# Routing in three pieces and one scatter a round in the output stage of an eight-core decoder block

### What is the reference?

```
m = sigmoid(gc) * y_conv + sigmoid(ga) * y_attn
x = x + m @ w_o
h = rms_norm(x, g_ffn)
# hier_moe(h): group top-1, then expert top-2 inside the group
g_prob = softmax(hf @ w_rg + b_rg)
p_g, gi = top_k(g_prob, 1)
e_sel = (hf @ w_re + b_re)[gi]
p_e, ei = top_k(softmax(e_sel), 2);  p_e = p_e / sum(p_e)
comb = p_g * p_e                       # weights of the two experts
y = sum over experts of (silu(h Wg) * (h Wu) * weight) Wd
out = rms_norm(x + y)
```

### Which lines change?

Routing gets a third piece. `route_a` (rounds 7, 11, 15, 19) ends where the group one-hot and the selected expert logits are there; the rest of it is the new `route_top`, one round later. `route_b` and ScalarE's part of the routing (`shares`) move from rounds 8, 12, 16 to 9, 13, 17; the last of each follows the last round. The scatters of slots 0 to 7 are issued one a round, in rounds 10 to 17; slots 8 and 9 follow in round 18, slots 10 and 11 in round 19, and slots 12 to 15 in round 20. No arithmetic is changed.

```diff
--- before.py
+++ after.py
@@ -1474,11 +1474,14 @@
                 at_least(e, e_x, 2 * (j - 2))
                 e.tensor_tensor(mT[j % 3][:], x1v[p][:], mcb[p][:], ALU.add).then_inc(g_mT, 1)
 
+            SCATTER = {r: [] for r in range(NS + 5)}
+            for j in range(8):
+                SCATTER[10 + j].append(j)
+            for r, js in ((18, (8, 9)), (19, (10, 11)), (20, (12, 13, 14, 15))):
+                SCATTER[r].extend(js)
             for r in tail_rounds((3, rs_), (1, mix)):
-                if r >= 8 and r % 4 == 0:
-                    k = (r - 8) // 4
-                    e.wait_ge(v_pos, k + 1)
-                    for j in range(4 * k, 4 * k + 4):
+                for j in SCATTER[r]:
+                        e.wait_ge(v_pos, j // 4 + 1)
                         e.indirect_dma_start(out=tok_d, out_offset=bass.IndirectOffsetOnAxis(ap=posi[:, j:j + 1], axis=0),
                                              in_=pa[:, j, :].bitcast(I32), in_offset=None).then_inc(d_sc, 16)
             e.wait_ge(d_sc, 16 * NS)
@@ -1620,12 +1623,15 @@
                 e.activation(h2t[j % 2][:], bf(bk[1][:])[:, 0:1024].rearrange("p (a b) -> p a b", a=8),
                              AF.Copy).then_inc(a_h2, 1)
 
+            def shares(k):
+                e.wait_ge(v_ro, k + 1)
+                e.activation(rt4[:, 1, :, :], rt4[:, 0, :, :], AF.Exp)
+                e.activation(rt1[:, 8, :], rt1[:, 7, :], AF.Tanh, scale=0.5).then_inc(a_ro, 1)
+
             for r in tail_rounds((0, at_), (3, sq), (4, h2)):
-                if r >= 8 and r % 4 == 0:
-                    k = (r - 8) // 4
-                    e.wait_ge(v_ro, k + 1)
-                    e.activation(rt4[:, 1, :, :], rt4[:, 0, :, :], AF.Exp)
-                    e.activation(rt1[:, 8, :], rt1[:, 7, :], AF.Tanh, scale=0.5).then_inc(a_ro, 1)
+                if r >= 9 and (r - 9) % 4 == 0:
+                    shares((r - 9) // 4)
+            shares(3)
 
         def dve_tail(e):
             v = Steps(e, v_step)
@@ -1699,6 +1705,8 @@
                 v.did(e.tensor_tensor(cb[:, k + 1, :], cb[:, k, :], csum, ALU.add))
                 e.wait_ge(v_step, v.n)
                 e.tensor_reduce(esel, t16[:].rearrange("p n g e -> p n e g"), AX.X, ALU.add).then_inc(v_oh, 1)
+
+            def route_top(k):
                 e.wait_ge(v_oh, k + 1)
                 v.did(e.tensor_reduce(m1_, esel, AX.X, ALU.max))
                 v.hold()
@@ -1740,10 +1748,13 @@
                 e.wait_ge(v_pos, k + 1)
 
             for r in tail_rounds((1, gated), (3, hbn), (4, lg), (2, x1)):
+                if r >= 9 and (r - 9) % 4 == 0:
+                    route_b((r - 9) // 4)
                 if r >= 8 and r % 4 == 0:
-                    route_b((r - 8) // 4)
+                    route_top((r - 8) // 4)
                 if r >= 7 and (r - 7) % 4 == 0:
                     route_a((r - 7) // 4)
+            route_b(3)
             table(e, v)
             dve_angles.n = v.n
 
```

### Where does the old version spend its time?

One profiled execution on the slowest core, in us unless ns is written; L12 is line 12 of the kernel. 1 busy time (PEld: TensorE's weight loads), 2 busy tenths in 40 slices (PEclk: granted clock), 3 DMA queues, 4 the chain that ended last, 5 costly groups with the idle time before them and its releaser, 6 DMA issues.

```text
span 1671.6 us, 37534 instructions; the slowest of 8 cores (1658.0 to 1671.6 us)
## 1 busy us (share of the span) xinstructions
PE 1328.5 (79%) x12025; PEld 796.2 (48%) x12025; DVE 1137.2 (68%) x1583; ACT 964.1 (58%) x1354; POOL 486.4 (29%) x1214
## 2 busy tenths in 40 slices
PE   2579999996899857776686878898876676499997
PEld 1367677775555412333343444554554453254443
DVE  3735455553688669999999999999953554333356
ACT  3345455345678668898997968988762222242222
POOL 4212222222221144322122122133423443420244
PEclk9789999999999857899998989999898988699999
DMA  9953333223485107443033032234408775346753
GB/s 177 185 119 102 88 100 100 68 78 108 128 177 139 37 21 109 64 64 59 19 52 53 24 53 33 46 62 64 64 18 267 254 242 185 102 136 214 241 177 138
DMA packets 86458, 182.54 MB, mean 109 GB/s; under 512 B 20800, under 2 KB 42432, under 8 KB 86272
## 3 DMA queue, kind: packets, MB, share of 16 engines
q0 software_dynamic: 24912, 73.02, 22.7%
q1 hardware_dynamic: 61360, 107.12, 21.5%
HBM read 174.08 MB, written 62.46 MB: 142 GB/s over the span
## 4 chain that ended last, share of the span: by engine, by line
PE 43%; DVE 19%; issue 19%; ACT 9%; DMA 4%; POOL 3%; SPq 1%; DVEq 0%; ACTq 0%; POOLq 0%
DVE s_jnk L1324 9%; PE banks L1896 8%; PE banks L736 6%; PE banks L1928 4%; PE banks L1075 4%; PE banks L1079 3%; ACT s_Ab L1274 3%; PE banks L716 2%; DVE s_jnk L1315 2%; PE banks L1562 2%; PE banks L749 2%; PE banks L780 2%; ACT s_Eb L1284 1%; DVE s_msk L1334 1%; DMA s_sgc<-x_own 1%
## 5 line engine op out<-in xcount | busy, mean ns | idle before, releaser
L1324 DVE TENSOR_SCALAR_CACHE_REDUCE s_jnk<-s_sc,s_stt 128x1024 uint8<-128x1024 f32 (+11 forms) x195 | 499.3, 2609 | 33.5 <-POOL s_stt L1412 25.9
L1284 ACT ACTIVATE s_Eb<-banks 128x1024 bf16<-128x1024 f32 x272 | 278.2, 1038 | 109.8 <-PE banks L1230 106.5
L1274 ACT ACTIVATE s_Ab<-banks 128x1024 bf16<-128x1024 f32 (+1 forms) x288 | 279.5, 1006 | 3.4 <-PE banks L1204 3.3
L1227 PE MATMUL banks<-s_ident,s_msk 128*128 128x512 bf16 x544 | 174.2, 404 | 87.1 <-DVE s_msk L1334 80.4
L1230 PE MATMUL banks<-s_qTb,s_KT 128*128 128x256 bf16 x1088 | 174.5, 286 | 0.0
L1409 POOL TENSOR_SCALAR s_stt<-s_stt,s_Q2tab 128x1 f32<-128x1 f32 x195 | 64.2, 329 | 340.7 <-DVE s_jnk L1324 336.5
L1230 PEld LDWEIGHTS banks<-s_qTb,s_KT 128*128 128x128 bf16 x1088 | 111.5, 102 | 82.6 <-issue 16.0
L1244 PE MATMUL banks<-s_V,s_Eb 128*128 128x66 bf16 x2176 | 115.7, 195 | 43.0 <-ACT s_Eb L1284 37.9
L1244 PEld LDWEIGHTS banks<-s_V,s_Eb 128*128 128x128 bf16 x2176 | 93.8, 99 | 103.6 <-issue 95.3
L1896 PE MATMUL banks<-s_wgu,s_h2T 128*128 x608 | 140.7, 379 | 0.4 <-issue 0.3
L1204 PE MATMUL banks<-s_kiT,s_qiTb 64*128 64x512 bf16 (+1 forms) x576 | 115.4, 413 | 13.2 <-ACT s_Ab L1274 8.7
(11 more groups left out here) (271 smaller groups left out, 2470.2 us busy)
## 6 DMA issues: line engine op xcount, KB each, us to landing
s_xtB<-x_full SPq DMA_DIRECT2D x32, 512.0 KB, 5.2
wgub_d<-w_gu POOLq DMA_DIRECT2D x32, 512.0 KB, 13.8
s_wgu<-wgub_d SPq DMA_DIRECT2D x32, 512.0 KB, 8.2
wdb_d<-w_down POOLq DMA_DIRECT2D x16, 512.0 KB, 14.1
s_xob<-x_own SPq DMA_DIRECT2D x16, 512.0 KB, 6.2
x_d<-s_x1r SPq DMA_DIRECT2D x16, 512.0 KB, 3.9
s_wd<-wdb_d SPq DMA_DIRECT2D x16, 512.0 KB, 16.0
s_xtB<-x_own SPq DMA_DIRECT2D x14, 512.0 KB, 7.6
```

The source lines that it names most:

```text
L1227: e.matmul(bk[b + hg][:, 0:512].rearrange("p (a b) -> p a b", a=4), msk[p][:, kb * 128:(kb + 1) * 128], ident[:].unsqueeze(1).to_broadcast ...
L1274: e.activation(Ab[k % 6][:, :, 0:W], two_[:, :, 0:W], AF.Relu).then_inc(a_ring, 1)
L1284: e.activation(Eb[k % 3][:], pair[b // 2][:].rearrange("p (a b) -> p a b", a=8), AF.Exp, scale=ATT_SCALE).then_inc(a_ring, 1)
L1324: e.tensor_scalar(jnk[p][:, 0:L], sc[m % 3][:, 0:L], stt[p][:, 2:3], 0.0, ALU.is_ge, ALU.add, accum_out=stt[p][:, 3:4]).then_inc(v_c[p], 1)
```

### How long did it take before?

| | before |
|---|---|
| measured time, median of 3 | 1674.06 us |
| profiled execution, its own time | 1673.43 us |
| its span, slowest core | 1671.6 us (cores 1658.0 to 1671.6) |
| busy share PE / DVE / ACT / POOL | 79% / 68% / 58% / 29% |
| mean granted TensorE clock by core | 0.911 to 0.920 |
| scatters (L1482), first and last start | 1325.8 and 1433.6 us |
| first gather of the expert stage (L1812) | 1438.7 us |

### Did it help?

The kernel now needs 0.86% less time.

The changed kernel took 1660.4 us, median of four runs (1657.34 to 1661.1), against 1673.98 us for the kernel before on the same chip (1670.55 to 1675.69): a ratio of 0.9914, 95% interval 0.9899 to 0.9929. That is 13.6 us less. In some executions the cores of one die ran several per cent longer at a lower granted clock; all times here are those of the other executions, and where only two of these were left they are given singly.

What follows compares the result with a forecast made beforehand. The output stage was taken as bound by the dependency chain through all engines once a round. 6 us per group, 18 us for three groups, less 4 us for loads: 1674 - 14 = 1660 us, 1652 to 1669 in 8 of 10 cases.

Steps and rivals of the forecast that it cites:

- The main cause: Output stage: GpSimd waits for route_b, then issues four scatters ahead of the reciprocal root; VectorE idles 6.68 us for it.
- the 12.8 us round falls to about 8.3: Output stage, round with route_b and four scatters: spreading the scatters should cut it from 12.82 to about 8.3 us.
- the new second piece about 1: Output stage: the moved larger half of route_a should keep about 1 us of the routing round's 3.3 us excess.
- 25.5 us for three rounds: Output stage, per group of four slots: 11.07 + 12.82 + 7.75 = 31.6 us before, about 25.5 after.
- The shorter first piece should keep under 0.5 us: Output stage, round of route_a: of its 3.3 us excess, the shortened route_a should keep under 0.5 us.
- The rounds without routing were taken as fixed at 7.75 us: Output stage: a round without routing was counted at 7.75 us in the group sum before the change.
- I take off 4 us: Output stage: short rounds should make gate tile loads end some waits, so 4 us is taken off the gain.
- The way to a slower kernel: Output stage: routing in three of four rounds delays gating, scatter traffic lengthens loads; about 1680 us; slower by over 0.3%: 0.03.

### Why the total came as forecast while terms of its sum did not

The forecast was 1660 us; 1660.4 us was measured. The main cause was named rightly, but the sum came out by luck: errors of opposite sign nearly cancelled. A round is counted here from one start of VectorE's normalisation to the next, as the median of eight cores in the profiled execution; the output stage runs from GpSimd's first mix to its first gather.

**The cause: GpSimd no longer waits for the positions and then issues four scatters ahead of the reciprocal root. Right.** Before, GpSimd waited 3.2 to 3.7 us in rounds 8, 12 and 16 for VectorE's `route_b`, spent about 5 us on four scatters, and only then made the root on which VectorE's normalisation hangs; VectorE waited 19.8 us in the stage for it on the profiled core, and 1.0 us after the change. With only the scatters spread over the rounds and the routing as before, the kernel took 1662.04 us, a ratio of 0.992, where the whole change has 0.9914; the stage fell by 12.7 of the change's 15.2 us. The larger part is the wait and not the issuing: with all four scatters still at once, but a round later, when their positions are long there, the stage fell by 9.2 us (ratio 0.9942).

**The size of that term: the 12.8 us round falls to about 8.3, and "the new second piece about 1" comes on top. Both off, in opposite directions.** The prediction's 25.5 us for three rounds needs both terms. With only the scatters spread, that round fell to 7.3 us in the first group, a microsecond below the forecast. The change puts `route_top` into it, and it took 8.5 us; with `route_top` back in `route_a`'s round it took 6.6 us. So the second piece costs its round 1.9 us and not 1. Moving it back brought nothing, though, as the round behind went from 6.6 to 8.1 us and the kernel ran at 1663.93 and 1666.15 us. The split of the routing is neither a gain nor a loss that these runs can tell from noise.

**"The shorter first piece should keep under 0.5 us" of the routing round's excess. Wrong.** That step read the excess of `route_a`'s round as VectorE's own time: 5.5 us of routing ahead of the next gating. The round stayed at 11.8 us with less than half of the work in it. TensorE's rank matmuls stand at the end of that round and wait for `route_a`'s one-hots; TensorE works in order, so the next round's transposes and products wait with them. That was 3.3 us a time, 12.9 us in the stage, before and after alike, and it is followed by products at the half clock (3.62 us in place of 1.95). The part of `route_a` that was moved away ran inside TensorE's restart and had cost nothing there. With the rank matmuls one round later that round fell to 8.1 us, the stage by 11.0 us more and the kernel to 1651.79 us. The Trainium skill, "TensorE: Matmul & The Clock Gate", section "Step-by-step: what each phase is for", says that matmuls stay in program order and only weight loads are pulled ahead. By that rule the trace agrees: no transpose of the next round passes the waiting rank matmul.

**The rounds without routing were taken as fixed at 7.75 us. Wrong, though over three groups it comes to almost nothing.** The round behind the scatters fell from 8.1 to 6.6 and from 8.4 to 6.6 us, but behind the third group it rose from 5.3 to 8.4 us. The kernel before shows two things in the first two that stem from the scatters. Core 5, round 8 into 9, VectorE, GpSimd and TensorE:

```profile
1331.84 3.00 DVE L1659 SCALAR_TENSOR_TENSOR s_pa<-s_x1r,s_trs,s_gfn 128x1024 bf16<-128x1024 f32 x1 [5.31 <-POOL s_trs L1468]
```

```profile
1331.64 2.11 POOL L1475 TENSOR_TENSOR s_mT<-s_x1v,s_mcb 128x1024 bf16<-128x1024 f32 x1
```

```profile
1335.09 1.01 PE L1571 MATMUL banks<-s_ident,s_pa 128*128 128x128 bf16 x8 [5.47 <-DVE s_pa L1659]
1335.90 3.62 PE L1553 MATMUL banks<-s_attnT,s_wao 128*128 128x128 bf16 x32
```

The late root sent the mix and the normalisation off together, and the normalisation took 3.0 us in place of 1.28, on all eight cores in rounds 9 and 13. And TensorE, idle for 5.5 us for want of it, came back at a lower clock (0.79 granted between 1331 and 1347 us; the 32 products took 3.62 us in place of 1.95). Which of the two is worth how much was not measured. Round 17 was short before because the products for its residual had been finished while VectorE waited 6.68 us for the root: the residual then started without a wait. After the change it waits 1.72 and 1.23 us for TensorE (core 6), so part of what was saved in round 16 is only waited for later.

**"I take off 4 us" for the loads. Not found.** VectorE's wait for the gate tile went from 14.3 to 15.4 us per core (medians of eight; the cores range from 9.6 to 22.8 and from 11.8 to 21.2), which is no difference that one execution each can show. The DMA engines do come near to being full: in the changed kernel's rounds 13 and 14 they are busy 0.98.

In sum, over the three groups: the rounds of `route_a` were to give 8.4 us and gave 0.8; the rounds of the scatters were to give some 10.5 and gave 13.5; the rounds behind them gave 0.2, where nothing was forecast; and the 4 us for the loads were not lost. So 7.6 us too little stand against 3.0 and 4 too much. By group, rounds 7 to 9 were forecast to go from 31.6 to 25.5 us and went from 32.6 to 26.9; the third group, rounds 15 to 17, gained only 2.8 us (29.2 to 26.4).

**The way to a slower kernel**, that three rounds of four would each lose the full length of their routing piece, did not come: after the change the rounds with `route_b` (9 and 13) take 6.6 us, where the rounds without routing behind them (10 and 14) take 6.1 and 7.6.

### What carries over to other kernels?

In a pipeline over several engines ask of every wait what stands behind it on the same engine: moving the issue of work to where its input is a round old gained 9 us here, without any work being removed. Do it on every engine that consumes the same result; here the scatters were moved, while TensorE's rank matmuls kept waiting for the same routing, for another 11 us of the stage. A round's excess over its neighbours is not the duration of what was added to it: read which engine idles last before the next round, and what it waits for, before pricing a split.

### What did the runs show of the hardware?

An indirect scatter of 128 rows held GpSimd for 0.96 to 1.15 us in the kernel before, and four in a row came 1.22 to 1.45 us apart. In the changed kernel three took 1.86 us (cores 4, 6 and 7, as at 1340.54 us on core 6). Over the six kernels measured here 17 scatters took 1.84 to 1.92 us, and each of them began while a normalisation on VectorE still had 0.9 us to run; where the normalisation began together with the scatter or behind it, the scatter took 1.05 us.

VectorE's normalisation, two fp32 inputs of 128x1024 in SBUF, took 1.28 us; where GpSimd's mix of the same size started ahead of it, or at most 0.04 us behind, the normalisation took 3.0 to 3.25 us and the mix 2.1. Where the mix started 0.06 us or more behind the normalisation, the mix took 2.6 to 3.2 us and the normalisation 1.28. The Trainium skill, "SBUF — State Buffer", section "Who interferes with whom", has this as a lock on a read port that the two engines share: a VectorE instruction with two SBUF inputs contends with a GpSimd instruction that reads SBUF, and issue order decides who blocks. Both orders in these traces agree with it.

TensorE's granted clock was 0.50 (1.2 GHz) in the 4.9 us that followed an idle time of 3.3 us, and 1.00 in a stretch of 29.5 us in which TensorE was busy 25.86 us.
